# Loads of the first down matrix placed one gate/up slab further back in the load queue

### What does this kernel compute?

```python
def swiglu(h, w_gate, w_up, w_down):
    return (jax.nn.silu(h @ w_gate) * (h @ w_up)) @ w_down

mod = (s_cond @ prm['w_ada'][l] + prm['b_ada'][l]).reshape(-1, N_MOD, D_MODEL)
hh = modulate(rms_norm(x, g[0]), mod[:, 0], mod[:, 1])
x = x + 0.5 * mod[:, 2][:, None, :] * swiglu(hh, prm['ffn1_gate'][l], prm['ffn1_up'][l], prm['ffn1_down'][l])
```

### Which lines change?

The loop that issues the loads of the first stage puts the pieces of the down matrix behind the slabs 4 to 8 of the gate/up matrix, where it had put them behind the slabs 3 to 7. The load of BD keeps its place behind slab 7 in the program and so stands ahead of piece 10.

```diff
         def ffn(fi):
             for use in ffn_uses(fi):
                 load(use)
-                if fi == 0 and use[0] == "f" and 3 <= use[2] < 8:
-                    for i in ((0, 1, 2, 3), (4, 5), (6, 7), (8, 9), (10,))[use[2] - 3]:
+                if fi == 0 and use[0] == "f" and 3 <= use[2] < 9:
+                    for i in ((), (0, 1, 2, 3), (4, 5), (6, 7), (8, 9), (10,))[use[2] - 3]:
                         load_down(fi, i)
                     if use[2] == 7:
                         e.dma_start(out=BD[:], in_=bd_d).then_inc(s_bd, 16)
```

### Where does the old version spend its time?

One profiled execution on the slowest core, in us unless ns is written; L12 is line 12 of the kernel. 1 busy time (PEld: TensorE's weight loads), 2 busy tenths in 40 slices (PEclk: granted clock), 3 DMA queues, 4 the chain that ended last, 5 costly groups with the idle time before them and its releaser, 6 DMA issues.

```text
span 1272.8 us, 17514 instructions; the slowest of 8 cores (1263.5 to 1272.8 us)
## 1 busy us (share of the span) xinstructions
PE 1189.5 (93%) x6400; PEld 554.5 (44%) x6400; DVE 568.2 (45%) x858; ACT 421.0 (33%) x601; POOL 118.3 (9%) x170
## 2 busy tenths in 40 slices
PE   1599999998979789999999999999998999999998
PEld 0244444443434344444444444444444544444443
DVE  1234321346688586444526754445555473422111
ACT  3351111135776885511111341111133472111000
POOL 1002000002325100010100001010000000110000
PEclk9799999999999789999999999999998999999999
DMA  9969984605342559579883158998513445892011
GB/s 179 201 114 155 170 147 87 113 1 93 97 85 50 104 97 162 94 135 169 132 151 67 29 100 146 157 163 151 96 34 98 86 84 99 137 160 51 18 58 58
DMA packets 27939, 137.68 MB, mean 108 GB/s; under 512 B 5072, under 2 KB 5328, under 8 KB 15952
## 3 DMA queue, kind: packets, MB, share of 16 engines
q0 software_dynamic: 22096, 121.12, 55.5%
q1 hardware_dynamic: 5760, 15.44, 3.6%
HBM read 249.25 MB, written 8.40 MB: 202 GB/s over the span
## 4 chain that ended last, share of the span: by engine, by line
PE 83%; DMA 6%; ACT 4%; DVE 3%; issue 3%; POOL 1%; DVEq 0%; ACTq 0%; POOLq 0%
PE pp L398 46%; PE pp L472 24%; DMA RING<-wgu 4%; PE pp L500 3%; DMA RING<-wada 2%; ACT SCR L888 2%; PE pp L828 1%; PE pp L688 1%; PE pp L665 1%; PE pp L572 1%; PE pp L545 1%; PE pp L671 1%; ACT WD L888 1%; ACT H L888 1%; ACT HID L888 1%
## 5 line engine op out<-in xcount | busy, mean ns | idle before, releaser
L398 PE MATMUL pp<-H,RING 128*128 128x512 bf16 x2880 | 633.1, 382 | 14.6 <-ACT H L888 6.2
L398 PEld LDWEIGHTS pp<-H,RING 128*128 128x128 bf16 x2880 | 281.7, 98 | 357.4 <-issue 27.8
L888 ACT ACTIVATE SCR<-pp 128x512 f32<-128x512 f32 (+1 forms) x222 | 148.2, 669 | 485.0 <-PE pp L398 464.5
L472 PE MATMUL pp<-HID,WD 128*128 128x512 bf16 x1408 | 306.5, 379 | 0.0
L1154 DVE TENSOR_TENSOR HID<-SCR,pp 128x512 bf16<-128x512 f32 x176 | 120.9, 687 | 371.0 <-PE pp L398 364.8
L472 PEld LDWEIGHTS pp<-HID,WD 128*128 128x128 bf16 x1408 | 137.0, 98 | 164.0
L1157 DVE SCALAR_TENSOR_TENSOR X<-pp,COEF,X 128x512 f32<-128x512 f32 x96 | 71.7, 751 | 185.7 <-PE pp L472 176.5
L888 ACT ACTIVATE SCR<-X 128x512 f32<-128x512 f32 (+1 forms) x96 | 58.8, 625 | 211.5 <-DVE X L1157 171.8
L1157 DVE SCALAR_TENSOR_TENSOR SCR<-RING,SCF,SCR 128x512 f32<-128x512 bf16 x133 | 99.6, 749 | 8.9 <-DVE SCR L1157 0.5
L888 ACT ACTIVATE H<-SCR,MOD,COEF 128x512 bf16<-128x512 f32 x96 | 71.4, 804 | 19.8 <-DVE MOD L1154 13.5
L1154 DVE TENSOR_TENSOR SCR<-X,SCR 128x512 f32<-128x512 f32 x96 | 62.6, 687 | 18.4 <-ACT SCR L888 17.0
(11 more groups left out here) (123 smaller groups left out, 639.0 us busy)
## 6 DMA issues: line engine op xcount, KB each, us to landing
RING<-wgu POOLq DMA_DIRECT2D x44, 1024.0 KB, 13.0
RING<-wada POOLq DMA_DIRECT2D x36, 1024.0 KB, 9.9
WD<-wdn POOLq DMA_DIRECT2D x44, 512.0 KB, 16.5
RING<-win POOLq DMA_DIRECT2D x5, 1024.0 KB, 8.0
X<-xin SPq DMA_DIRECT2D x2, 2048.0 KB, 17.0
RING<-wout POOLq DMA_DIRECT2D x4, 1024.0 KB, 10.1
yout<-X SPq DMA_DIRECT2D x16, 256.0 KB, 2.0
RING<-btab POOLq DMA_DIRECT2D x4, 896.0 KB, 8.0
```

Of the source, the lines that this page charges most:

```text
L398: ins = e.matmul(out, wv[:, k, cols], H[:, k, tk(t)], start=k == 0, stop=k == 7)
L472: ins = e.matmul(PS[4 + g % 2], WD[:, f, d * 128:(d + 1) * 128], HID[:, f, tk(t)], start=f == 0, stop=f == NF - 1)
L888: return e.activation(out=out, in_=in_, func=func, **kw)
```

### How long did it take before?

| | us |
|---|---|
| median of 3 runs | 1269.0 (1268.66 to 1271.23) |
| the profiled execution | 1274.43, span 1272.8 |
| TensorE matmul busy | 1189.5 (93%) |
| VectorE / ScalarE / GpSimd busy | 568.2 / 421.0 / 118.3 |
| chain that ended last: matmuls (PE) | 83% |
| chain that ended last: DMA | 6% |
| size of a slab (gate/up or modulation) as written to RING | 1024 KB |
| size of a piece of the down matrix as written to WD | 512 KB |
| TensorE's waits for gate/up slabs, 36 to 260 us | 5.8 in two waits, the longest 3.4 |

### What did the forecast say?

TensorE was taken to bound the stage, except where it waits for slabs 2 and 6; 1269 us plus 7 us for one megabyte more ahead of slab 6 gave 1276 us, between 1271 and 1281 in 8 of 10 cases.

### What happened to the run time?

Run time went up by 0.53%.

| | before | after |
|---|---|---|
| median, us | 1270.12 (4 runs) | 1276.89 (4 runs) |
| ratio | | 1.0053, 95% interval 1.0035 to 1.007 |
| profiled execution, span of its slowest core, us | 1274.43, 1272.8 | 1276.74, 1275.1 |

The kernel is 6.8 us slower; the interval of the ratio makes that 4.4 to 8.9 us. Executions in which one die ran at a lower clock are left out of every ratio and mean here.

A forecast was written before the change was run, and what follows sets the result against it.

The forecast's parts named there:

- One megabyte more ahead of slab 6 sets the loss, about 7 us: Gate/up stage: six pieces instead of four stand behind the idle time ahead of slab 6, adding about +7 us to TensorE's time.
- The forecast's 6.8 to 7.2: Price per MB: 7 MB from 88.68 to 139.18 us, 7.2 us each, nearer 6.8 without the first load's start-up.
- Slab 2 gains nothing from an emptier queue: First batch of loads: if the queue serves in order, removing pieces 0 to 3 leaves slab 2's 3.37 us wait.
- the rival of the forecast: Pieces share engines with slabs 2 and 3; slab 2 lands at once, 1269 us; faster 0.06, within 0.2% 0.10.
- A wait for slab 5 only takes from slab 6's wait: Gate/up stage: slab 5 falls into the same megabyte and may bring a wait, which only takes from slab 6's.
- Slab 6 as the one thing that sets the loss: Gate/up stage: slab 6 was already the last thing awaited, so its whole delay, about +7 us, goes into TensorE's time.
- Up to 2 us more for slab 8: Slab 8: three pieces more ahead at 3.5 us each, against TensorE being 7 us later, up to 2 us more.
- The slower matmuls behind slab 6's wait were there before: After a wait 48 matmuls took 12.21 us against 10.55; this loss existed before the change.

### Why the time came out as forecast, and which steps did not

The gate/up weights come as slabs of 1 MB and the down matrix as pieces of 0.5 MB, with slabs of a modulation matrix between them, all on one load queue; TensorE takes the gate/up slabs in order.

The cause: 2 MB of the down matrix left a stretch in which the DMA engines then did nothing (from 70 to 88 us) and came back into a full queue. Behind the idle time, one megabyte more stands ahead of slabs 5, 6 and 7 of the gate/up matrix and of the modulation slab between 5 and 6, and a megabyte and a half ahead of slab 8. TensorE, which had reached slab 6 with a wait of 1.4 us before, now goes on with it at 142.0 us instead of 136.9 (means of the eight cores of one execution each), starts the down matmuls at 211.7 instead of 206.4, and takes as long from there as before (1061.0 us against 1060.7). The medians differ by 6.8 us, 1270.1 to 1276.9. With two of the four displaced pieces put back ahead of the idle time, so that slabs 5 to 7 had as much ahead of them as before, the loss was gone (0.9995 times the time before, 0.9984 to 1.0006).

- **One megabyte more ahead of slab 6 sets the loss, about 7 us: held, with a price that is too high and in part made good by luck.** The medians gave 6.8 us, and the mean span of the eight cores over all executions rose by 6.7 (1266.4 us in 12 executions before, 1273.1 in 4 after, which were not taken side by side). With two megabytes more, when six pieces were put behind slab 4, it rose by 12.4 (1278.8 in 3 executions), 6.2 each. From 120 to 140 us, with the DMA engines full, a core's loads moved 168 to 172 GB/s before the change, at which 1 MB takes 6.1 to 6.2 us by estimate. The forecast's 6.8 to 7.2 divides a stretch in which the engines were not full throughout (their busy share was 0.26 from 88 to 92 us and 0.70 from 96 to 100 in core 3). What made the single megabyte cost 6.7 and not 6.2 is not shown. The traces, one execution each, moved slab 6 by 5.1 us with one megabyte and 12.5 with two; the traced execution before was the longest of its kernel (1274.4 us, the four behind the median 1268.7 to 1271.4).
- **Slab 2 gains nothing from an emptier queue: held.** TensorE went on with it at 63.1 us after and 63.3 before, with a mean wait of 2.7 us in both: 2 MB taken away behind slab 2 moved it by less than 0.3 us in the mean. So the rival of the forecast, by which those pieces had shared the engines with slab 2 and it now lands at once, falls. The Trainium skill's page DMA: Bandwidth & Descriptors says, under "Two DMAs through the same engine are not ordered", that the descriptors of one queue of one engine start in order, and this trace agrees.
- **A wait for slab 5 only takes from slab 6's wait: held.** It was 2.8 us in the mean. When slab 5 had no more ahead of it than before and slab 6 was kept late, the loss stayed (1.0057, 1.0039 to 1.0074).
- **Slab 6 as the one thing that sets the loss: too narrow.** The forecast took slab 6 as the last thing awaited, added a term for slab 8 and left out slab 7, which lands one megabyte late as well. With slab 6 on time and only slabs 7 and 8 late, TensorE waited 4.5 us for slab 7 and the kernel was 1.0058 (1.0042 to 1.0075) times as long as before; with only slabs 5 and 6 late it was 1.0076 (1.0051 to 1.01). Either is enough, so the loss is a maximum over the slabs and not a sum: in the changed kernel slab 7's delay hides behind slab 6's. It is close: where only slabs 7 and 8 were late, TensorE went on with slab 7 at 155.0 us in the mean, and after the change it wants slab 7 at about 156.0 (142.0, where it went on with slab 6, and 14.0 for the 64 matmuls between, in core 0).
- **Up to 2 us more for slab 8: didn't come.** The forecast's own figures, three pieces at 3.5 us against 7, give 3.5 and not 2. One core of eight waited for it, 0.19 us; in the others TensorE came to it no sooner than the slab.
- **The slower matmuls behind slab 6's wait were there before: wrong for seven of eight cores.** The forecast read it from core 3 (12.21 us for 48 matmuls); the other seven took 10.52. After the change two cores took 12.21. In seven cores the slowing now sits behind slab 5's wait: 16 matmuls took 5.06 us in core 0, with a granted clock of 0.74 from 126 to 131 us, against 3.61 in core 4, where it was 1.00 from 122 to 126. There it cost nothing, since slab 6 wasn't there yet.

### What carries over to other kernels?

When loads share one queue, put those that nobody wants yet into the stretches where the queue would run dry, and count for each later load how many bytes stand ahead of it since the queue last ran dry. Here the delay was about the time that those bytes took, and the loss was set by the load whose delay outlasted the others at its reader, not by the sum. Undoing one late load can then prove little, when the next one in line is as late; make each part of the queue late by itself and see whether it is enough. A wait that the profile reads from one core should be looked up in the others before it goes into a sum.

### What was not expected of the hardware?

A late load held TensorE up through another engine. VectorE computes with the modulation slabs and also forms the product of gate and up, from which TensorE goes on. With four pieces of the down matrix put behind slab 5 and two behind slab 4, VectorE waited 12.0 us for a modulation slab in the slowest core; the product behind that in its program came late, and TensorE waited 6.08 us for it. In the changed kernel the same wait of VectorE was 6.9 us in core 0 (4.9 before), and TensorE waited 0.6 to 2.0 us for the product in five of eight cores; slab 6 still came last in all of them.
